# The MLP of a decoder layer as seven half-size products per pair of output tiles

## The chip, the cores and the metric

The kernel runs on one core of a Trainium2 chip. The metric is the device time of one execution in microseconds; the times below are of three runs, and the profile is of one more execution.

## The reference

One inference step of a hybrid decoder layer: RMSNorm, a combined input projection, three token mixers (sparse attention, a gated recurrence, gated linear attention), a gated merge, an output projection and a residual; then RMSNorm, an MLP and a residual; then a final RMSNorm. Prompt and sample tokens lie together: 1024 + 32 = 1056 columns. The part that the change touches is

```python
def _mlp(h, w1, w2):
    a = jax.nn.relu(jnp.einsum('btd,df->btf', h, w1))
    return jnp.einsum('btf,fd->btd', a * a, w2)
...
    x = x + _mlp(_rmsnorm(x, lw['norm_mlp_g']), lw['mlp_w1'], lw['mlp_w2'])
```

with 1024 channels and 4096 hidden ones, all in float32. The outputs are the normed tokens and the mixers' caches and states.

## The kernel before

Activations lie transposed: 128 channels on the partitions, 8 such tiles (`KD`), 1056 tokens (`T`) in the free dimension. A float32 matrix is used as two float16 ones, a high part and the rest: a product is high x high, high x low and low x high, so three matmuls for each tile of the contraction and each chunk of tokens.

`norm` (L258) makes `hH` and `hL` from `xT`: VectorE scales a tile (L341, one operand in PSUM), ScalarE copies it to float16 (L300), GpSimd or, for three of the eight, VectorE subtracts (L353, L332). Ahead of it SyncE loads the first four weight tiles (L376), and the first one is split (L380, L384).

`Dense` (L356) is the pipeline of output tiles. A tile of weights, 1024 x 128 in float32 (512 KB), is loaded into one of four slots of `w32` (L393). ScalarE scales it by 64 and writes the high part `wH` (`split_hi`, L406), VectorE writes the rest to `wL` (`split_lo`, L413: one instruction with two inputs in SBUF). `multiply` (L416) runs 8 contraction tiles x 3 parts x 3 chunks of 352 tokens, 72 matmuls, each with a weight load of its own, into three PSUM banks; two sets of banks alternate.

`mlp` (L2225) goes through four groups of 1024 hidden channels. A group has 8 tiles of the first layer and 8 of the second. TensorE's loop over tiles has two tiles in its body (L2265, L2271). Of a first-layer tile VectorE takes max(x, 0) out of PSUM (L2300), ScalarE squares it to float16 (L2283), GpSimd squares it in float32 and subtracts (L2321, L2324). A second-layer tile is added to `xT` by VectorE (L2303). In the last group the new `xT` is squared on ScalarE (L2173) and added up on VectorE (L2180) for the final norm. All order comes from semaphores that each engine waits on in its own program order; SyncE waits until a slot's low split is done (L392).

Elsewhere in the kernel, and used below for prices: `merge` has splits of half-size weight blocks (L2109 on ScalarE, L2134 on VectorE) and subtractions on GpSimd (L2165); `gla` has subtractions of 512 columns on GpSimd (L1991); prompt attention (L1231) is a loop of four turns over a long body on TensorE, in which matmuls of 352 columns (L1129), of scores (L1200) and of values (L1224) lie one behind another.

Of the kernel before, what the change touches and what calls it, by code (L numbers as in the profile page):

```python
# [2224 lines left out]
def mlp(k, dn):  # L2225
# [3 lines left out]
    nc, d, xT, aH, aL = k.nc, k.d, k.xT, k.mH, k.mL  # L2229
    NG = FF // D  # L2230
    assert dn.n == 2 * KD * NG
    hi_made, squared, lo_made = k.sem("mp_ahi"), k.sem("mp_sq"), k.sem("mp_alo")
    xsquared, xadded = k.sem("mp_xsq"), k.sem("mp_xadd")
    with nc.sbuf_tensor("mprelu", [P, 2, T], F32) as relu, nc.sbuf_tensor("mpxsq", [P, 2, T], F32) as xsq, nc.sbuf_tensor("mpsq", [P, T], F32) as sq, nc.Block() as block:

        def groups(eng, body):


            with eng.Fori(0, NG - 1) as g:
                for t in range(2 * KD):  # L2240
                    body(g, t, g * 16 + t)
            for t in range(2 * KD):
                body(NG - 1, t, (NG - 1) * 16 + t)

        def last(i):
            return isinstance(i, int) and i + 1 == dn.n

        @block.sync
        def _(sp):
            def load(g, t, i):  # L2250
                src = w_tile(d['mlp_w1'], g * D + t * P) if t < KD else \
                    d['mlp_w2'][bass.ds(g * D, D), (t - KD) * P:(t - KD + 1) * P].rearrange("(kt p) n -> p kt n", p=P)
                dn.load(sp, i, t % 4, src, first=isinstance(i, int) and i < 4)

            for t in range(2 * KD):
                load(0, t, t)
            with sp.Fori(1, NG) as g:
                for t in range(2 * KD):
                    load(g, t, g * 16 + t)

        @block.tensor
        def _(pe):
            dn.start_pe(pe)
            with pe.Fori(0, NG) as g:
                with pe.Fori(0, KD // 2) as j:  # L2265
                    for u in range(2):
                        dn.multiply(pe, g * 16 + j * 2 + u, u, k.hH, k.hL)

                dn.multiply(pe, g * 16 + KD, 0, aH, aL, ready=lambda pe, kt: pe.wait_ge(lo_made, g * 8 + (kt + 3)))
                dn.multiply(pe, g * 16 + KD + 1, 1, aH, aL)  # L2270
                with pe.Fori(1, KD // 2) as j:  # L2271
                    for u in range(2):
                        dn.multiply(pe, g * 16 + j * 2 + (KD + u), u, aH, aL)

        @block.scalar
        def _(act):
            def tile(g, t, i):
                if not last(i):
                    nxt = (t + 1) % 16
                    dn.split_hi(act, i + 1, nxt % 4, g * 4 + (t + 1) // 4)  # L2280
                if t < KD:
                    act.wait_ge(dn.evacuated, i + 3)
                    nc.scalar.activation(aH[:, t, :], relu[:, t % 2, :], ACT.Square).then_inc(hi_made, 1)  # L2283
                elif isinstance(i, int):
                    act.wait_ge(dn.evacuated, i + 3)
                    square(k, act, t - KD, xsq, xsquared, xadded)
# [4 lines left out]
        @block.vector
        def _(dve):
            def tile(g, t, i):
                if not last(i):
                    dn.split_lo(dve, i + 1, (t + 1) % 4)
                dn.wait_tile(dve, i)
                ps = dense_out(k.ps, t % 2)
                if t < KD:
                    dve.wait_ge(lo_made, g * 8 + (t + 1))
                    ins = nc.vector.tensor_scalar(cols3(relu[:, t % 2, :]), ps, 1 / WS, 0.0, ALU.mult, ALU.max)  # L2300
                else:
                    dve.wait_ge(dn.evacuated, i + 2)
                    ins = nc.vector.scalar_tensor_tensor(cols3(xT[:, t - KD, :]), ps, 1 / WS, cols3(xT[:, t - KD, :]), ALU.mult, ALU.add)  # L2303
                ins.then_inc(dn.evacuated, 1)
                if isinstance(i, int) and t >= KD + 2:
                    add_square(k, dve, t - KD - 1, xsq, xsquared, xadded)
# [4 lines left out]
            add_square(k, dve, KD - 1, xsq, xsquared, xadded)

        @block.gpsimd
        def _(pool):
            pool.sem_inc(lo_made, 2)
            with pool.Fori(0, NG) as g:
                for t in range(KD):
                    n = g * 8 + t
                    pool.wait_ge(dn.evacuated, g * 16 + (t + 3))
                    pool.wait_ge(lo_made, n + 2)  # L2320
                    nc.gpsimd.tensor_tensor(sq[:, :], relu[:, t % 2, :], relu[:, t % 2, :], ALU.mult).then_inc(squared, 1)  # L2321
                    pool.wait_ge(squared, n + 1)
                    pool.wait_ge(hi_made, n + 1)
# [201 lines left out]
```

## Time and profile before

| | |
|---|---|
| median of 3 runs | 2421.88 us |
| lowest, highest | 2419.75, 2430.71 us |
| the profiled execution | 2421.98 us |
| its span | 2420.4 us |
| granted TensorE clock, mean | 0.939 |

How to read it. An engine's busy time is the union of its instructions' times; a share of the span is an average over stages. A matmul's duration reaches past the start of the next one, so TensorE's pace is read from the starts. "Idle before" is the time in which the engine had nothing running ahead of an instruction, with what ended it. PEclk is the granted TensorE clock: 1.00 is 2.4 GHz, 0.50 is 1.2 GHz. The MLP stage lies between 1700 and 2391 us of the span.

### The profile page before, as it was taken

The page shows a single profiled execution, that of the slowest core. Times are in us where ns is not written, and L with a number is a line of the kernel's source. Part 1 is how long each engine was busy: PE and PEld are TensorE (multiplying, and loading weights), DVE is VectorE, ACT ScalarE, POOL GpSimd, SP SyncE. Part 2 cuts the span into 40 slices and gives each one's busy share as a digit, 9 for nine tenths or more (in the row PEclk, how much of TensorE's full clock was granted, in tenths as well). Part 3 has the DMA queues.
Part 4 walks back from the last instruction along what each step waited for, and adds up shares of the span by engine and source line. Part 5 has one row for each costly group of instructions (what it writes and reads, how often), then busy time and mean ns, then how long its engine had stood idle before and what let it go on. Part 6 is the DMA issues. An engine that isn't in the chain of part 4 may idle for free. (4 is left out here: it accounts for less than half of the span.)

```text
span 2420.4 us, 37774 instructions
## 1 busy us (share of the span) xinstructions
PE 2147.9 (89%) x14280; PEld 1437.8 (59%) x14280; DVE 863.1 (36%) x1637; ACT 701.1 (29%) x1285; POOL 330.9 (14%) x245
## 2 busy tenths in 40 slices
PE   4889966798998989989499969896999999999998
PEld 2445634576776667655366646564566666666666
DVE  4211141554544445454633444524222221221223
ACT  5112221343443434424333224312110110211212
POOL 4200022300000000000101111101430420510410
PEclk7998978899999999989799989997999999999999
DMA  6421442111111111131110024421111111111111
GB/s 210 115 69 49 149 122 66 53 46 37 54 36 55 36 37 54 37 84 35 28 44 9 21 98 138 136 107 35 52 47 49 50 46 52 44 51 52 43 35 72
DMA packets 191808, 154.45 MB, mean 64 GB/s; under 512 B 9200, under 2 KB 178310, under 8 KB 191370
## 3 DMA queue, kind: packets, MB, share of 16 engines
q1 hardware_dynamic: 182250, 140.01, 19.0%
q0 software_dynamic: 4640, 10.60, 1.6%
q10 hardware_dynamic: 4800, 2.30, 0.3%
q8 instruction: 70, 1.15, 0.2%
q14 instruction: 48, 0.39, 0.1%
HBM read 125.71 MB, written 31.33 MB: 65 GB/s over the span
## 5 line engine op out<-in xcount | busy, mean ns | idle before, releaser
L426 PE MATMUL ps<-hH,wH 128*128 128x352 f16 x1536 | 319.2, 317 | 47.7 <-ACTq L399 27.8
L426 PE MATMUL ps<-hL,wH 128*128 128x352 f16 x1536 | 318.0, 317 | 0.0
L426 PE MATMUL ps<-hH,wL 128*128 128x352 f16 x1536 | 317.2, 316 | 0.0
L413 DVE SCALAR_TENSOR_TENSOR wL<-w,wH 128x1024 f16<-128x1024 f32 x98 | 120.0, 1225 | 324.4 <-ACT wH L406 310.3
L426 PEld LDWEIGHTS ps<-hH,wH 128*128 128x128 f16 x1536 | 151.7, 99 | 134.0 <-issue 49.2
L426 PE MATMUL ps<-mH,wH 128*128 128x352 f16 x960 | 196.4, 314 | 9.5 <-DVEq L399 8.1
L426 PEld LDWEIGHTS ps<-hL,wH 128*128 128x128 f16 x1536 | 152.3, 99 | 82.4
L426 PEld LDWEIGHTS ps<-hH,wL 128*128 128x128 f16 x1536 | 151.8, 99 | 81.7
L426 PE MATMUL ps<-mL,wH 128*128 128x352 f16 x960 | 196.4, 314 | 0.0
L426 PE MATMUL ps<-mH,wL 128*128 128x352 f16 x960 | 196.0, 313 | 0.0
L1252 ACT COPY oL<-ps 128x512 f32<-128x512 f32 (+7 forms) x256 | 103.0, 402 | 297.2 <-PE ps L1211 297.2
L1129 PE MATMUL ps<-hH,wH 128*128 128x352 f16 x576 | 183.4, 318 | 5.2 <-ACT cmpT L1141 4.6
L1129 PE MATMUL ps<-hL,wH 128*128 128x352 f16 x576 | 182.5, 317 | 0.0
L1129 PE MATMUL ps<-hH,wL 128*128 128x352 f16 x576 | 182.4, 317 | 0.0
L406 ACT ACTIVATE wH<-w 128x1024 f16<-128x1024 f32 x98 | 102.6, 1047 | 247.1 <-PE ps L426 225.4
L1224 PEld LDWEIGHTS ps<-vN,oL 128*128 128x128 f32 x1056 | 132.9, 192 | 9.3 <-issue 3.1
L1224 PE MATMUL ps<-vN,oL 128*128 128x64 f32 x1056 | 132.7, 269 | 2.3 <-DVE oacc L1341 1.9
L426 PEld LDWEIGHTS ps<-mH,wH 128*128 128x128 f16 x960 | 94.0, 98 | 59.6 <-DVE wL L384 8.4
L2303 DVE SCALAR_TENSOR_TENSOR xT<-ps,xT 128x1056 f32<-128x1056 f32 x32 | 40.2, 1257 | 245.0 <-PE ps L426 245.0
L426 PEld LDWEIGHTS ps<-mL,wH 128*128 128x128 f16 x960 | 94.2, 98 | 49.8
L1211 PE MATMUL ps<-cst,oL 128*128 128x128 f32 (+7 forms) x592 | 110.8, 280 | 14.6 <-ACT oL L1252 14.6
L426 PEld LDWEIGHTS ps<-mH,wL 128*128 128x128 f16 x960 | 94.1, 98 | 49.7
(411 smaller groups left out, 2910.3 us busy)
## 6 DMA issues: line engine op xcount, KB each, us to landing
w<-in_mlp_w SPq DMA_DIRECT2D x64, 512.0 KB, 4.0
w<-in_w_in SPq DMA_DIRECT2D x32, 512.0 KB, 3.9
gw<-in_w_in SPq DMA_DIRECT2D x26, 512.0 KB, 4.7
gates<-cmpT SPq DMA_DIRECT2D x24, 528.0 KB, 3.0
mgsg<-gates SPq DMA_DIRECT2D x24, 528.0 KB, 4.3
mgw<-in_w_branch SPq DMA_DIRECT2D x24, 256.0 KB, 2.8
xTd<-xT SPq DMA_DIRECT2D x1, 4224.0 KB, 13.8
xT<-xTd SPq DMA_DIRECT2D x1, 4224.0 KB, 13.7
```

Source lines behind the costliest of these rows:

```text
L406: self.k.nc.scalar.activation(self.k.wH[:, slot % 2, :, :], self.k.w32[:, slot, :, :], ACT.Copy, scale=WS).then_inc(self.hi, 1)
L413: self.k.nc.vector.scalar_tensor_tensor(self.k.wL[:, slot % 2, :, :], self.k.w32[:, slot, :, :], WS, self.k.wH[:, slot % 2, :, :], ALU.mul ...
L426: ins = nc.tensor.matmul(k.ps[:, 3 * parity + c, 0:CH], w[:, kt, :], x[:, kt, c * CH:(c + 1) * CH], start=(kt == 0 and x is inH and w is w ...
L1129: ins = nc.tensor.matmul(k.ps[:, D_BANK + unit % 2, 0:CH], w[:, n % 2, kt, :], x[:, kt, c * CH:(c + 1) * CH], start=(kt == 0 and w is k.wH ...
L1211: ins = nc.tensor.transpose(k.ps[0:n, T_BANK, u * P:(u + 1) * P], prob[:, j % 3, (a + u) * P:(a + u) * P + n], k.c('ident'))
L1224: ins = nc.tensor.matmul(k.ps[:, O_BANK, 0:DH], probT[0:n, j % 3, u, :], v, start=(u == 0), stop=(u == len(tiles) - 1))
L1252: copy(probT[0:n, j % 3, a:a + len(tiles), :].rearrange("p u n -> p (u n)"), k.ps[0:n, T_BANK, 0:w]).then_inc(out, 1)
L2303: ins = nc.vector.scalar_tensor_tensor(cols3(xT[:, t - KD, :]), ps, 1 / WS, cols3(xT[:, t - KD, :]), ALU.mult, ALU.add)
```

## The change

The MLP takes its output tiles in 32 pairs: 4 groups (`GROUP` = 8 pairs) of 4 first-layer and 4 second-layer pairs. For a pair, the weights are a matrix of 2 x 2 blocks, A11 to A22 (128 outputs x 512 of the contraction), and the activations B11 to B22 (512 of the contraction x 528 tokens). Instead of eight block products there are seven, P1 to P7, of A11, A12, A22 and of four sums of A blocks with B11, B21, B22 and four sums T1 to T4 of B blocks; the four output blocks are sums of the seven. A product is 4 contraction tiles x 3 parts x 2 chunks of 264 tokens, 24 matmuls.

`Wino` takes the place of `Dense` there: four buffers of half-size split weights in a ring (`ring`), the same four slots of `w32`. GpSimd forms the four sums of weight blocks of the next pair (`sums`), in place in `w32` but for one; ScalarE and VectorE split seven half-size blocks a pair, three products ahead (`split(p + 3)`). PSUM holds four products in two banks each. P1 and P5 are copied out by ScalarE, the others are combined on VectorE. In a first-layer pair, VectorE makes max(x, 0) * x of four output blocks in one instruction each, GpSimd adds the copy of P5 to two of them and forms the T blocks for the second layer; ScalarE writes the high halves of the seven blocks, VectorE the low halves of the three B blocks, GpSimd those of the four T blocks. In a second-layer pair, GpSimd adds six block terms to `xT` and VectorE three.

`norm_wino` takes the place of the second `norm`: it writes the scaled tiles in float32, splits B11 and B21 only, and forms T1. The other block sums of h, their splits and the first weight sums stand at the start of `mlp`. TensorE's loop has one group of 56 products as its body, four turns; the other engines' programs are written out for all 224 products.

```diff
+UNITS = ('B11', 'B21', 'B22', 'T1', 'T2', 'T3', 'T4')
+FACTOR = {'P1': 'B11', 'P2': 'B21', 'P3': 'B22', 'P4': 'T4', 'P5': 'T1', 'P6': 'T2', 'P7': 'T3'}
...
+ORDER = ('P1', 'P2', 'P6', 'P7', 'P4', 'P5', 'P3')
...
+    def ring(self, p):
+        r = p % 4
+        return tuple(w[:, r // 2, r % 2 * 4:r % 2 * 4 + 4, :] for w in (self.k.wH, self.k.wL))
...
+            for kt in range(KD):
+                nc.vector.scalar_tensor_tensor(cols3(nxt.x[kt // 4][:, kt % 4, :]), cols3(xT[:, kt, :]), k.vec[:, gcol + kt:gcol + kt + 1],
+                                               dense_out(k.ps, 0), ALU.mult, ALU.mult).then_inc(scaled, 1)
+            dve.wait_ge(scaled, KD)
+            tt(nxt.spare[0], nxt.x[0][:, :, HT:T], nxt.x[0][:, :, 0:HT], ALU.subtract)
+            for p in range(2):
+                dve.wait_ge(nxt.hi, p + 1)
+                nc.vector.scalar_tensor_tensor(nxt.ring(p)[1], nxt.quarter(0, 1, p + 1), WS, nxt.ring(p)[0],
+                                               ALU.mult, ALU.subtract).then_inc(nxt.lo, 1)
...
+            def product(p, g, g0):
+
+                n, q = seq[p]
+                u, first = FACTOR[q], first_layer(n)
+                rel = lambda per, value: g * per + value - g0 * per if isinstance(g, int) else g * per + value
+                pe.wait_ge(wn.lo, rel(PER, p + 1))
+                m, r = (n, ORDER[ORDER.index(q) - 4]) if ORDER.index(q) >= 4 else (n - 1, ORDER[ORDER.index(q) + 3])
+                if r in ('P1', 'P5'):
+                    pe.wait_ge(copied, rel(2 * GROUP, copied_at(m, r)))
+                else:
+                    pe.wait_ge(evac, rel(5 * GROUP, evac_at(m, r)))
+                if first and u in H_ORDER:
+                    pe.wait_ge(h_lo, H_ORDER.index(u) + 1)
+                wH, wL = wn.ring(p)
+                xH, xL = (wn.h if first else wn.a)[u]
+                for kt in range(4):
+                    if n % GROUP == FIRST and kt in (0, 2, 3):
+                        made = n - FIRST + max(kt, 1)
+                        if u[0] == 'B':
+                            pe.wait_ge(b_lo, rel(3 * FIRST, b_at(made, u)))
+                        else:
+                            pe.wait_ge(t_lo, rel(4 * FIRST, t_at(made, u)))
+                    for w, x in ((wH, xH), (wH, xL), (wL, xH)):
+                        for c in range(2):
+                            ins = nc.tensor.matmul(k.ps[:, 2 * (p % 4) + c, 0:HC], w[:, kt, :], x[:, kt, c * HC:(c + 1) * HC],
+                                                   start=(kt == 0 and w is wH and x is xH), stop=(kt == 3 and w is wL))
+                ins.then_inc(mult, 1)
+
+            with pe.Fori(0, NG) as g:
+                for p in range(PER):
+                    product(p, g, 0)
...
+            def split(p):
+                n, q = seq[p]
+                if p >= 4:
+                    act.wait_ge(mult, p - 3)
+                if q in ('P1', 'P2'):
+                    wn.wait_tile(act, n, 1)
+                elif q == 'P4':
+                    wn.wait_tile(act, n, 2)
+                else:
+                    act.wait_ge(summed, summed_at(n, q))
+                nc.scalar.activation(wn.ring(p)[0], weight(n, q), ACT.Copy, scale=WS).then_inc(wn.hi, 1)
...
+            split(2)
+            h_high('T2')
+            for p, (n, q) in enumerate(seq):
+                for u in H_BEFORE.get(p, ()):
+                    h_high(u)
+                if p + 3 < N:
+                    split(p + 3)
+                if first_layer(n) and q == 'P6':
+                    a_high(n, 'B11')
+                if first_layer(n) and q == 'P5':
+                    a_high(n, 'B21')
+                if n and first_layer(n - 1):
+                    for u in {'P1': ('T2',), 'P2': ('B22', 'T3'), 'P7': ('T4', 'T1')}.get(q, ()):
+                        a_high(n - 1, u)
+                if n > PAIRS - FIRST and q in ('P2', 'P6'):
+                    square_x(n - 1, ('P2', 'P6').index(q))
+                if q in ('P1', 'P5'):
+                    copy_out(p, n, q)
...
+            tt(hx['T2'], hx['B22'], hx['T1'], ALU.subtract).then_inc(h_made, 1)
+            split(2)
+            h_low('T2')
+            for p, (n, q) in enumerate(seq):
+                for u in H_BEFORE.get(p, ()):
+                    h_low(u)
+                if p + 3 < N:
+                    split(p + 3)
+                if n > PAIRS - FIRST and q in ('P7', 'P5'):
+                    add_square(2 * (n % GROUP - FIRST) - 2 + ('P7', 'P5').index(q))
+                if n and first_layer(n - 1) and q == 'P6':
+                    b_low(n - 1, 'B22')
+                if q in ('P2', 'P6', 'P7', 'P4', 'P3'):
+                    out(p, n, q)
+                if first_layer(n):
+                    for u in {'P2': ('B11',), 'P4': ('B21',), 'P3': ('B12', 'B22')}.get(q, ()):
+                        square(n, u)
+                    for u in {'P6': ('B11',), 'P5': ('B21',)}.get(q, ()):
+                        b_low(n, u)
...
+            def sums(n, which):
+                A11, A12, A21, A22 = (wn.quarter(n, i, j) for i in (1, 2) for j in (1, 2))
+                for q in which:
+                    if q == 'P5':
+                        wn.wait_tile(pool, n, 1)
+                        wn.wait_tile(pool, n, 2)
+                        if n:
+                            pool.wait_ge(wn.lo, pos[n - 1, 'P5'] + 1)
+                        ins = tt(s1[:, :, :], A21, A22, ALU.add)
+                    else:
+                        pool.wait_ge(summed, summed_at(n, q) - 1)
+                    if q == 'P7':
+                        ins = tt(A21, A11, A21, ALU.subtract)
+                    elif q == 'P6':
+                        pool.wait_ge(wn.lo, pos[n, 'P1'] + 1)
+                        ins = tt(A11, s1[:, :, :], A11, ALU.subtract)
+                    elif q == 'P3':
+                        pool.wait_ge(wn.lo, pos[n, 'P2'] + 1)
+                        ins = tt(A12, A12, A11, ALU.subtract)
+                    ins.then_inc(summed, 1)
+
+            sums(0, ('P5', 'P7', 'P6', 'P3'))
+            tt(hx['T3'], hx['B22'], hx['B12'], ALU.subtract).then_inc(h_shared, 1)
+            pool.wait_ge(h_made, 1)
+            tt(hx['T4'], hx['B21'], hx['T2'], ALU.subtract).then_inc(h_shared, 1)
...
+            for n in range(PAIRS):
+                if not first_layer(n):
+                    pool.wait_ge(copied, copied_at(n, 'P1'))
+                    pool.wait_ge(evac, evac_at(n, 'P2'))
+                    x_add(n, '11+1', one)
+                    pool.wait_ge(evac, evac_at(n, 'P6'))
+                    x_add(n, '12+2', c12)
+                    pool.wait_ge(evac, evac_at(n, 'P7'))
+                    x_add(n, '21+3', c22)
+                    x_add(n, '22+3', c22)
+                    if n + 1 < PAIRS:
+                        sums(n + 1, ('P5', 'P7', 'P6'))
+                    pool.wait_ge(copied, copied_at(n, 'P5'))
+                    pool.wait_ge(x_added, x_added_at(n, '22+3'))
+                    x_add(n, '12+5', five)
+                    x_add(n, '22+5', five)
+                    if n + 1 < PAIRS:
+                        sums(n + 1, ('P3',))
+                    continue
+                sums(n + 1, ('P5', 'P7', 'P6'))
+                pool.wait_ge(copied, copied_at(n, 'P5'))
+                pool.wait_ge(evac, evac_at(n, 'P4'))
+                tt(c12, c12, five, ALU.add).then_inc(joined, 1)
+                tt(c22, c22, five, ALU.add).then_inc(joined, 1)
+                sums(n + 1, ('P3',))
+                pool.wait_ge(joined, joined_at(n, 'B22'))
+                pool.wait_ge(squared, squared_at(n, 'B12'))
+                tt(five, c12, c11, ALU.subtract).then_inc(t_made, 1)
+                pool.wait_ge(squared, squared_at(n, 'B22'))
+                pool.wait_ge(t_made, t_made_at(n, 'T1'))
+                tt(t2, c22, five, ALU.subtract).then_inc(t_made, 1)
+                tt(t3, c22, c12, ALU.subtract).then_inc(t_made, 1)
+                t_low(n, 'T2')
+                t_low(n, 'T3')
+                pool.wait_ge(b_lo, b_at(n, 'B21'))
+                tt(c21, c21, t2, ALU.subtract).then_inc(t_made, 1)
+                t_low(n, 'T4')
+                t_low(n, 'T1')
...
-            mp = Dense(k, "mp", 2 * FF // P, ahead=[w_tile(d['mlp_w1'], i * P) for i in range(4)])
-            norm(k, "n2", VG2, mp)
+            mp = Wino(k, "mp")
+            norm_wino(k, VG2, mp)
```

## Rows read from the trace of the kernel before

**Rows 1.** The page's first part: busy time, share, instructions of each engine.

```profile
PE 2147.9 (89%) x14280; PEld 1437.8 (59%) x14280; DVE 863.1 (36%) x1637; ACT 701.1 (29%) x1285; POOL 330.9 (14%) x245
```

**Rows 2.** Windows: length, busy (count) of PE, PEld, DVE, ACT, POOL, PEclk, DMA, GB/s.

```profile
1720.00:2000.00 280.00, 280.00 (x1879) 183.66 (x1877) 63.52 (x52) 42.07 (x41) 77.76 (x31) 1.00 0.17 51
```

**Rows 3.** Timeline, TensorE in the MLP: start, length, instruction, count, idle before.

```profile
1700.24 1.04 PE L426 MATMUL ps<-hH,wH 128*128 128x352 f16 x3 [19.93 <-DVEq L399]
...
1704.60 1.08 PE L426 MATMUL ps<-hH,wL 128*128 128x352 f16 x3
1705.48 1.00 PE L426 MATMUL ps<-hH,wH 128*128 128x352 f16 x3
...
1707.21 0.61 PE L426 MATMUL ps<-hH,wH 128*128 128x352 f16 x3
...
1721.97 0.61 PE L426 MATMUL ps<-hH,wH 128*128 128x352 f16 x3
...
2390.09 0.61 PE L426 MATMUL ps<-mH,wL 128*128 128x352 f16 x3
```

**Rows 4.** Timeline, TensorE in prompt attention: matmuls of 4 columns.

```profile
443.19 0.21 PE L1200 MATMUL ps<-kcH,oH 128*128 128x4 f16 x1
443.26 0.17 PE L1200 MATMUL ps<-kcL,oH 128*128 128x4 f16 x1
443.29 0.31 PE L1129 MATMUL ps<-hH,wH 128*128 128x352 f16 x1
```

**Rows 5.** Groups of instructions; two lines' durations (ns min/median/max).

```profile
L2321 POOL TENSOR_TENSOR mpsq<-mprelu 128x1056 f32<-128x1056 f32 x32 | 62.3, 1947 | 445.7 <-DVE mprelu L2300 445.7
...
L1991 POOL TENSOR_TENSOR oL<-wL,oH x9: 422/1157/3642, 1369.9 to 1418.2; 128x512 f16<-128x512 f32 x8, 128x128 f16<-128x128 f32 x1
...
L2134 DVE SCALAR_TENSOR_TENSOR mgwL<-mgw,mgwH x24: 674/684/2376, 1424.6 to 1557.7; 128x512 f16<-128x512 f32 x24
...
L2303 DVE SCALAR_TENSOR_TENSOR xT<-ps,xT 128x1056 f32<-128x1056 f32 x32 | 40.2, 1257 | 245.0 <-PE ps L426 245.0
...
L2109 ACT ACTIVATE mgwH<-mgw 128x512 f16<-128x512 f32 x24 | 15.1, 627 | 38.8 <-PE ps L2099 26.4 <-DMA mgw<-in_w_branch 12.0
```

**Rows 6.** Timeline, VectorE and GpSimd side by side, in the MLP and in merge.

```profile
1749.78 1.23 DVE L413 SCALAR_TENSOR_TENSOR wL<-w,wH 128x1024 f16<-128x1024 f32 x1 [2.10 <-ACT wH L406]
1749.87 3.18 POOL L2324 TENSOR_TENSOR mL<-mpsq,mH 128x1056 f16<-128x1056 f32 x1
...
1447.78 2.19 POOL L2165 TENSOR_TENSOR mL<-mgacc,mH 128x1056 f32 x1 [29.19 <-ACT mH L2120]
1448.14 2.38 DVE L2134 SCALAR_TENSOR_TENSOR mgwL<-mgw,mgwH 128x512 f16<-128x512 f32 x1 [1.76 <-ACT mgwH L2109]
```

**Rows 7.** Timeline, the norm ahead of the MLP: first scaling, last subtraction.

```profile
1680.35 3.76 DVE L341 SCALAR_TENSOR_TENSOR n2tmp<-xT,vec,ps 128x1056 f32<-128x1056 f32 x3 [3.98 <-PE ps L290]
...
1696.93 2.18 POOL L353 TENSOR_TENSOR hL<-n2tmp,hH 128x1056 f16<-128x1056 f32 x1 [0.21 <-ACT hH L300]
```

**Rows 8.** Attention's loop: a group, TensorE's waits (total, times, longest), a return.

```profile
L1129 PE MATMUL ps<-hH,wH 128*128 128x352 f16 x576 | 183.4, 318 | 5.2 <-ACT cmpT L1141 4.6
...
PE ps L1200 <- issue: 13.1, 3, 4.5
...
588.82 0.18 PE L1200 MATMUL ps<-kcH,oH 128*128 128x4 f16 x1 [4.09 <-issue]
```

**Rows 9.** Windows after the MLP: length, PE busy (count), PEclk, DMA, GB/s.

```profile
2394.00:2396.00 2.00, 1.15 (x10) 0.94 0.00 0
...
2400.00:2402.00 2.00, 2.00 (x11) 0.50 0.00 0
2402.00:2404.00 2.00, 2.00 (x17) 0.86 0.36 147
```

**Rows 10.** Timeline, the MLP's end: additions to ssq, the next stage's first matmuls.

```profile
2391.91 2.61 DVE L2180 TENSOR_TENSOR ssq<-ssq,mpxsq 128x1056 f32<-128x1056 f32 x2
...
2394.85 2.93 PE L2345 MATMUL ps<-cst,ssq 128*128 128x1 f32 x18 [4.15 <-PEq L2234]
```

More of the change, by code:

```diff
@@ L2222, in _ @@
             dn.multiply_all(pe, k.mH, k.mL)
[L2225 to L2246, printed above, removed]
+HT = T // 2
@@ new lines, in norm_wino, with part @@
+def norm_wino(k, gcol, nxt):
+    nc, xT = k.nc, k.xT
+    summed, ms_ready, root_ready, step = k.sem("n2_summed"), k.sem("n2_ms"), k.sem("n2_root"), k.sem("n2_step")
+    diag_ready, spread, scaled, hi_ready = k.sem("n2_diag"), k.sem("n2_spread"), k.sem("n2_scaled"), k.sem("n2_hi")
+    NC = NT + 1
+    with nc.sbuf_tensor("n2dg", [P, NC, P], F32) as diag, nc.sbuf_tensor("n2st", [P, 4, 16], F32) as st, nc.Block() as block:
+        ms, root, y, t2 = (st[:, i, 0:NC] for i in range(4))
+        def part(kt):
+            u = 'B11' if kt < 4 else 'B21'
+            return nxt.x[kt // 4][:, kt % 4, 0:HT], nxt.h[u][0][:, kt % 4, :], nxt.h[u][1][:, kt % 4, :]
@@ L2248, in _ @@
         @block.sync
         def _(sp):
[L2250 to L2259, printed above, removed]
+            for n in range(2):
+                for i in range(2):
+                    nxt.load(sp, n, i)
@@ L2261, in _ @@
         @block.tensor
         def _(pe):
[L2263 to L2273, printed above, removed]
+            for t in range(NC):
+                w = P if t < NT else TS
+                ins = nc.tensor.matmul(k.ps[0:w, 7, t:t + 1], k.ssq[:, t * P:t * P + w], k.c('ones')[:, 0:1], start=True, stop=True)
@@ L2275, in _ @@
+            ins.then_inc(summed, 1)
+            pe.wait_ge(diag_ready, 1)
+            for c in range(3):
+                ins = nc.tensor.matmul(k.ps[:, c, 0:CH], k.c('ones'), diag[:, :, :].rearrange("p t n -> p (t n)")[:, c * CH:(c + 1) * CH],
+                                       start=True, stop=True)
+            ins.then_inc(spread, 1)
         @block.scalar
         def _(act):
[L2277 to L2286, printed above, removed]
@@ L2291, in _ @@
         @block.vector
         def _(dve):
[L2293 to L2306, printed above, removed]
@@ L2313, in _ @@
         @block.gpsimd
         def _(pool):
[L2315 to L2323, printed above, removed]
-                    nc.gpsimd.tensor_tensor(aL[:, t, :], sq[:, :], aH[:, t, :], ALU.subtract).then_inc(lo_made, 1)
+            for kt in range(KD):
+                x, hi, lo = part(kt)
+                pool.wait_ge(hi_ready, kt + 1)
+                nc.gpsimd.tensor_tensor(lo, x, hi, ALU.subtract)
```

255 lines of the change are left out of this document (249 added, 6 removed).

## The prediction

> **What bounds the kernel now.** I read the engines' shares first: TensorE is busy for 89% of the span [rows 1]. An average over stages says little, so I cut out the MLP by windows: between 1720 and 2000 us TensorE is busy for 280.00 of 280 us at a granted clock of 1.00, VectorE for 63.5, ScalarE for 42.1 and GpSimd for 77.8 us, DMA is at 0.17 [rows 2]. The timeline gives the stage's ends: the first matmul starts at 1700.24 us, the last group of three at 2390.09 us, so it lasts some 690.5 us [rows 3]. Nothing but TensorE's stream ends late there. Its pitch is 14.76 us over 99 matmuls (1707.21 to 1721.97), 0.1491 us for 352 columns: 352/2.4 GHz is 0.1467, so 0.0024 us is fixed. The 4608 matmuls make 687.0 us; the rest is the start at half clock (0.88 us for three until 1705.5).
>
> **The stream.** The change has 32 x 7 products of 24 matmuls of 264 columns: 5376 matmuls at 0.1100 + 0.0024 = 0.1124 us, 2.70 us a product, 18.9 us a pair, 604.3 us in all: 82.7 us less. That weight loads stay hidden at the shorter pitch is read from the shortest matmuls in the trace: two of 4 columns, each with its own load of 128, start 0.07 us after the one and 0.03 us before the next [rows 4], below 0.1124.
>
> **The port that GpSimd and VectorE share.** Here the change adds most: in a first-layer pair GpSimd has 14 instructions (4 weight sums, 2 joins, 4 block sums, 4 low halves), VectorE 19, ScalarE 16. Prices [rows 5]: GpSimd takes 1.157 us for 512 columns to f16 (median) and 1.947 us for 1056 in f32, so about 1.04 for a weight sum, 1.07 for a block sum, 1.18 for a low half. VectorE takes 0.684 us for 512 and 1.257 for 1056, so 0.70 for 528; ScalarE 0.627 for 512, about 0.63 for 528. Alone, none fills 18.9 us: 15.3, 13.3, 10 us.
>
> But they don't run beside each other. VectorE's split (two SBUF inputs) starts at 1749.78 and ends at 1751.01; GpSimd's subtraction, issued at 1749.87, takes 3.18 us, where the like one takes 2.18 [rows 6, 7]. The other way round, a split of 0.68 us takes 2.38 beside a GpSimd subtraction [rows 6]. In each, the loser ends its own time less about 0.14 us after the holder ends (1751.01 to 1753.05 is 2.04; 1449.97 to 1450.52 is 0.55). VectorE's reads of PSUM are not held up: I let these alone run beside GpSimd. Of VectorE's 19, 14 read SBUF twice (7 splits, 4 squares, 3 low halves). At worst each of the 28 hands over: 13.3 us for GpSimd + 14 x 0.555 = 21.1 us, already over 18.9.
>
> I laid the three engines' instructions of one pair out in program order, the waiting one taking the port next, time zero at the end of the pair before. GpSimd's last weight sum ends at 1.3; PSUM copy of P3 on VectorE 0.2 to 0.9; squares until 1.85 and 2.55; T1 3.5; low split of P7 4.0; T2 4.9; then ScalarE, queued behind T2: its high half 5.55, copy of P1 6.15, split of P4 6.8; low halves of T2 7.2, P4's weights 7.8, T3 9.3; square B11 9.9; T4 10.8; P5's weights 11.35; low T4 13.1; low B11 13.65; low T1 14.7; P3's weights 15.25; then alternately the next pair's sum for P5 16.15, weights of P1 16.7, sum for P7 17.6, square B21 18.15, sum for P6 19.05, weights of P2 19.6, join 20.5, low B21 21.05, join 21.95, weights of P6 22.5. P3 is copied from 22.5 on instead of 0.2: a pair takes 22.3 us of the chain, against 18.9 on TensorE.
>
> Who waits: product P3 needs its weights at 16.2, so the first such pair has 1.0 us to spare. A group of four first-layer pairs starts fresh (its first pair has no block sums of a pair before). Pair 1: no stall. Pair 2: 15.25 + 22.3 against 18.9 + 16.2, 2.45 us. Pair 3: 22.2 - 18.9 = 3.3 us. Pair 4, the first of the second layer, needs T2 of pair 3 in its third product at 7.4: it comes at 66.7 + 7.2 = 73.9, TensorE is there at 62.45 + 7.4 = 69.85: 4.05 us. The weights of P6 of pair 5, behind GpSimd's additions to x: 0.6 us. Then second-layer pairs have 10 GpSimd and 7 colliding VectorE instructions, some 14 us, and catch up. So 10.4 us a group, 41.6 us for four. By the schedule's error (a pair at 21 or 24 us instead of 22.3) it is 27 to 63 us; zero if the port doesn't decide.
>
> **TensorE's loop.** Before, a turn of the inner loop is 144 matmuls. After, it is 56 products, 1344 matmuls, four turns, three returns. The one long loop of the trace, attention's, has at least 432 matmuls a turn (three groups like L1129's 576 over four turns [rows 8]): at three places, its returns by their number, TensorE waits 13.1 us for nothing that the profile shows, 4.09 us in the one I looked at [rows 8]. I take 4.3 us a return. A gap of 4.15 us also costs the clock: behind the one at the MLP's end it falls to 0.50 just before 2396 us and is back past 2402 [rows 9, 10], some 6 us at half speed, 3 us lost. Three returns: 3 x 7.3 = 22 us; the bound below is nothing, above 26. The Trainium skill's "Runtime: NRT & Kernel Launch", section "Instruction fetch mechanics", says that a taken branch to code outside the fetched window stalls for a DMA, and gives TensorE 2,048 instructions; 2 x 1344 are more. The trace agrees by its 4.09 us. If the rule didn't hold here and the gap were attention's own, the sum would be 22 us lower. The same clock loss may follow the 4.05 us stall of pair 4; I take 6 us in all for four, between 0 and 12.
>
> **Start, norm and tail.** The norm's scaling starts at 1680.35 us and its last GpSimd instruction ends at 1699.11 [rows 7]. After: 8 scalings of 1.26 (1690.4), then the block sum T1 of 2112 columns (2.4 us) beside half-size low halves, and two small splits: about 1695.6. 3.5 us less.
> The first pair waits for block sums of h, which nothing covers. From the stage's start: VectorE's T2 2.4; three weight sums on GpSimd 5.35; ScalarE's split 6.05 and T2 high 8.0; GpSimd's T3 (3.7 us, holds the port) 10.5; T2 low 12.75, where P6 can start instead of at 8.7; T4 16.3; T3 low 18.5 and P7's weights 19.2; T4 low 21.6, P4's weights 22.3; T1 and B22 low 28.4, P5's weights 29.1; P3's weights 32.3. P3 ends at 35 to 39 by the clock, against 22.4 for an unhindered first pair with the same cold start: 15 us more (12 to 17).
> At the end two additions to ssq (1.25 us each by the pair of 2.61 [rows 10]) stand behind the last block instead of one, after a shorter copy: 0.7 us.
> At nothing: the transfers. 1 MB per 18.9 us stands against 1 MB per 21.5 now, DMA is at 0.17, and SyncE's waits on the low splits free a slot over half a pair ahead; if that cover went, a pair would wait for a transfer of about 4 us.
>
> **Sum,** against the profiled 2421.98 us (span 2420.4; the runs' median is 2421.88, so nothing to shift): -82.7 stream, -3.5 norm, +15 first pair, +41.6 port, +22 returns, +6 clock, +0.7 tail: -0.9, so 2421 us. With the bounds of the port (-15, +21), the returns (+4), the clock (6 either way) and the start (3) taken as independent, this case's own range is 2404 to 2444.
>
> **Rivals.**
> *The port doesn't decide.* Instructions interleave so that a pair's chain stays under 18.9 us; for it: single engines need at most 15.3. Against: the 28 hand-overs alone make 21.1. Then port and clock terms go: 2421 - 47.6 = 2373 us.
> *The returns are free.* Attention's gaps may be its own data; DMA was crowded there, in the MLP it is not. Then 2421 - 22 = 2399 us.
> *Slower: the port takes whole instructions.* If each of the 28 pays its full time after a hand-over, without the 0.14 us overlapped, or the wakes between engines cost as much, a pair takes 22.3 + 3 = 25.3 us. It decides from 24 us on. A group then stalls for 3 x 3 us more: +36, 2457 us. For it: I priced wakes at 0.05 to 0.15 us, and 49 instructions a pair wait on each other. Against: the overlap in both directions [rows 6].
> *The change doesn't do what it says:* if the shorter matmuls still took 0.149 us, 5376 would make 802 us and the kernel 2618. Rows 4 speak against it.
>
> **Chances.** Forecast 0.40, port free 0.12, returns free 0.18, whole instructions 0.28, no shorter pitch 0.02. The measurement tells about 0.5%, 12 us, from no change. Faster: 0.05 + 0.12 + 0.14 = 0.31. Same: 0.30 + 0.04 + 0.02 = 0.36. Slower: 0.05 + 0.26 + 0.02 = 0.33. The range takes in free returns and whole instructions, and leaves out the free port and the long pitch: 2385 to 2460.
>
> **What would show it.** Groups of three matmuls 0.337 us apart in the MLP. TensorE idle by 2 to 4 us in first-layer pairs, before P3 (released by VectorE's split) and in the first second-layer pair (by GpSimd's low half of T2), none in later ones. GpSimd medians of f32 sums above 1.1 us. Three gaps of about 4 us, released by nothing, a quarter of the stage apart, with clock 0.5 behind each. A first pair of about 35 us. It is wrong if first-layer pairs come at 19 us, or if the second layer stalls too: then the order of waits, not the port, decides.

## The result and the profile after

The changed kernel takes 2435.51 us (median of nine executions, 2433.86 to 2445.26) against 2422.50 for the kernel before on the same chips: a ratio of 1.0056 with a 95% interval of 1.0041 to 1.0071. The forecast was no change, -0.9 us; it came out 13 us slower, inside the range but past what a measurement tells from no change. One of the nine, that of 2445.26 us, shows a mean granted clock of 0.941, the others 0.933 to 0.935. The profiled executions are 2434.61 and 2421.98 us, 12.6 apart; all sums below are made against these.

The page's first part, as in [rows 1]: more matmuls in less busy time, and GpSimd busy for more than twice as long.

```profile
PE 2086.6 (86%) x15048; PEld 1513.3 (62%) x15048; DVE 1220.2 (50%) x2009; ACT 837.5 (34%) x1594; POOL 759.1 (31%) x570
```

The same window as [rows 2], and one of 20 us behind each of the four waits for T2 that are read below (length, busy and count of PE, PEld, DVE, ACT, POOL, clock, DMA share, GB/s). TensorE, which left no gap here before, is now idle for 34 of 280 us; GpSimd is at 233 instead of 78 us, VectorE at 214 instead of 64.

```profile
1720.00:2000.00 280.00, 245.48 (x2077) 204.17 (x2075) 214.39 (x210) 97.35 (x169) 233.50 (x155) 0.96 0.17 50
1817.89:1837.89 20.00, 20.00 (x158) 16.53 (x159) 11.48 (x13) 7.26 (x13) 18.74 (x14) 0.88 0.18 53
1989.39:2009.39 20.00, 20.00 (x161) 16.68 (x162) 11.63 (x13) 7.29 (x13) 18.73 (x14) 0.90 0.18 53
2160.86:2180.86 20.00, 20.00 (x164) 16.57 (x165) 11.35 (x13) 7.16 (x13) 18.75 (x14) 0.92 0.19 54
2331.85:2351.85 20.00, 19.86 (x164) 16.52 (x164) 11.63 (x13) 6.92 (x13) 18.74 (x14) 0.93 0.18 53
```

TensorE's timeline from its first matmul in the MLP: the waits of the first pair (7.52 before P6, 1.98 before P7, 3.64 before P5), the start of its P3 (1733.14) and of pair 1 (1736.21), P3 of pair 1 (1754.34), the wait for T2's low half inside P6 of the first pair of the second layer (5.20), the five waits of one first-layer pair (before P6, P7, P4, P5 and P3), and the three returns of the loop (1890.22, 2061.64, 2232.66), the last with the pitch behind it. The second return is put down to VectorE, but e4_unrolled, below, has no wait at that place without the loop.

```profile
1696.42 0.62 PE L2477 MATMUL ps<-hH,wH 128*128 128x264 f16 x2 [15.69 <-DVEq L2564]
1711.13 0.60 PE L2477 MATMUL ps<-hL,wH 128*128 128x264 f16 x2 [7.52 <-DVE oH L2573]
1718.55 0.39 PE L2477 MATMUL ps<-hL,wH 128*128 128x264 f16 x2 [1.98 <-DVE wL L2569]
1727.91 0.60 PE L2477 MATMUL ps<-hH,wH 128*128 128x264 f16 x2 [3.64 <-DVE wL L2569]
...
1733.14 0.65 PE L2477 MATMUL ps<-hH,wH 128*128 128x264 f16 x2
...
1736.21 0.39 PE L2477 MATMUL ps<-hH,wH 128*128 128x264 f16 x2
...
1754.34 0.39 PE L2477 MATMUL ps<-hH,wH 128*128 128x264 f16 x2 [0.97 <-DVE wL L2569]
...
1817.89 0.62 PE L2477 MATMUL ps<-oL,wH 128*128 128x264 f16 x2 [5.20 <-POOL mL L2694]
...
1890.22 0.40 PE L2477 MATMUL ps<-hH,wH 128*128 128x264 f16 x2 [1.69 <-issue]
...
1949.69 0.38 PE L2477 MATMUL ps<-hH,wH 128*128 128x264 f16 x2 [0.97 <-DVE wL L2569]
1958.23 0.39 PE L2477 MATMUL ps<-hL,wH 128*128 128x264 f16 x2 [0.28 <-DVE wL L2569]
1962.22 0.39 PE L2477 MATMUL ps<-hL,wH 128*128 128x264 f16 x2 [1.13 <-DVE wL L2569]
1966.33 0.39 PE L2477 MATMUL ps<-hL,wH 128*128 128x264 f16 x2 [1.25 <-DVE wL L2569]
1969.66 0.39 PE L2477 MATMUL ps<-hH,wH 128*128 128x264 f16 x2 [0.47 <-DVE wL L2569]
1973.49 0.38 PE L2477 MATMUL ps<-hH,wH 128*128 128x264 f16 x2 [0.97 <-DVE wL L2569]
...
1989.39 0.62 PE L2477 MATMUL ps<-oL,wH 128*128 128x264 f16 x2 [5.20 <-POOL mL L2694]
...
2061.64 0.40 PE L2477 MATMUL ps<-hH,wH 128*128 128x264 f16 x2 [2.01 <-DVE wL L2569]
...
2232.66 0.40 PE L2477 MATMUL ps<-hH,wH 128*128 128x264 f16 x2 [1.80 <-issue]
2232.89 0.39 PE L2477 MATMUL ps<-hL,wH 128*128 128x264 f16 x2
2233.11 0.39 PE L2477 MATMUL ps<-hH,wL 128*128 128x264 f16 x2
```

Two things are read from it. A first-layer pair takes 23.80 us (P3 to P3, 1949.69 to 1973.49) where its matmuls need 18.9. And a group of eight pairs, from one T2 stall to the next, takes 171.5 us (1817.89 to 1989.39) where its 56 products need 151.1. GpSimd's timeline through that pair shows that nearly every sum takes 1.6 to 1.8 us.

```profile
1950.68 1.60 POOL L2678 TENSOR_TENSOR w<-w 128x512 f32<-128x512 f32 x1
1952.36 1.62 POOL L2681 TENSOR_TENSOR w<-mps,w 128x512 f32<-128x512 f32 x1
1954.10 1.59 POOL L2722 TENSOR_TENSOR mpc<-mpc 128x528 f32<-128x528 f32 x1
1955.65 1.76 POOL L2723 TENSOR_TENSOR mpc<-mpc 128x528 f32<-128x528 f32 x1
1957.37 1.71 POOL L2684 TENSOR_TENSOR w<-w 128x512 f32<-128x512 f32 x1
...
1963.10 1.30 POOL L2731 TENSOR_TENSOR mpc<-mpc 128x528 f32<-128x528 f32 x1
```

Two lines' durations over the run (ns min, median, max) give the price without company: T3 is formed while VectorE waits for ScalarE, and takes 1.30 us every time, where the sum used 1.07; VectorE's split takes 0.67 alone and up to 1.79 beside GpSimd.

```profile
L2731 POOL TENSOR_TENSOR mpc<-mpc x16: 1292/1299/1303, 1743.9 to 2329.4; 128x528 f32<-128x528 f32 x16
...
L2569 DVE SCALAR_TENSOR_TENSOR wL<-w,wH x190: 674/1176/1790, 1703.1 to 2392.4; 128x512 f16<-128x512 f32 x190
```

### The profile page after: what moved, and what is told of

Read it like the earlier page. It is cut to its first block and busy times, and to the rows that moved or that the text cites. A ratio compares the mean times of both kernels' runs of the same rounds, so it can differ in the third digit from the quotient of the medians.

```text
span 2433.0 us, 40961 instructions
## 1 busy us (share of the span) xinstructions
PE 2086.6 (86%) x15048; PEld 1513.3 (62%) x15048; DVE 1220.2 (50%) x2009; ACT 837.5 (34%) x1594; POOL 759.1 (31%) x570
## 5 line engine op out<-in xcount | busy, mean ns | idle before, releaser
L2569 DVE SCALAR_TENSOR_TENSOR wL<-w,wH 128x512 f16<-128x512 f32 x190 | 245.1, 1294 | 128.8 <-ACT wH L2499 128.8
L1129 PE MATMUL ps<-hH,wH 128*128 128x352 f16 x576 | 184.2, 320 | 5.1 <-ACT cmpT L1141 4.6
L426 PE MATMUL ps<-hH,wH 128*128 128x352 f16 x768 | 160.8, 319 | 27.8 <-ACTq L399 27.8
L1129 PE MATMUL ps<-hL,wH 128*128 128x352 f16 x576 | 183.4, 318 | 0.0
L1129 PE MATMUL ps<-hH,wL 128*128 128x352 f16 x576 | 183.1, 318 | 0.0
L2477 PE MATMUL ps<-oL,wH 128*128 128x264 f16 x768 | 152.3, 281 | 22.0 <-POOL mL L2694 20.8
L2499 ACT ACTIVATE wH<-w 128x512 f16<-128x512 f32 x190 | 114.7, 624 | 160.7 <-PE ps L2477 96.9
L426 PE MATMUL ps<-hL,wH 128*128 128x352 f16 x768 | 160.2, 318 | 0.0
L426 PE MATMUL ps<-hH,wL 128*128 128x352 f16 x768 | 159.9, 318 | 0.0
L2698 POOL TENSOR_TENSOR xT<-xT,mpc 128x528 f32<-128x528 f32 x96 | 145.5, 1536 | 31.2 <-DVE xT L2594 16.4
L2477 PE MATMUL ps<-oL,wL 128*128 128x264 f16 x768 | 151.8, 280 | 0.0
L2477 PE MATMUL ps<-oH,wH 128*128 128x264 f16 x768 | 151.3, 279 | 0.0
L2477 PE MATMUL ps<-hH,wH 128*128 128x264 f16 x512 | 101.4, 280 | 38.9 <-DVE wL L2569 19.8
```

The lines of the kernel that those rows point to most:

```text
L426: ins = nc.tensor.matmul(k.ps[:, 3 * parity + c, 0:CH], w[:, kt, :], x[:, kt, c * CH:(c + 1) * CH], start=(kt == 0 and x is inH and w is w ...
L1129: ins = nc.tensor.matmul(k.ps[:, D_BANK + unit % 2, 0:CH], w[:, n % 2, kt, :], x[:, kt, c * CH:(c + 1) * CH], start=(kt == 0 and w is k.wH ...
L2477: ins = nc.tensor.matmul(k.ps[:, 2 * (p % 4) + c, 0:HC], w[:, kt, :], x[:, kt, c * HC:(c + 1) * HC], start=(kt == 0 and w is wH and x is x ...
L2499: nc.scalar.activation(wn.ring(p)[0], weight(n, q), ACT.Copy, scale=WS).then_inc(wn.hi, 1)
L2569: stt(wn.ring(p)[1], weight(n, q), WS, wn.ring(p)[0], ALU.mult, ALU.subtract).then_inc(wn.lo, 1)
L2698: tt(x, x, other, ALU.add).then_inc(x_added, 1)
```

## The experiments

e5_lean, e6_lean_start and e7_lean_unrolled are medians of four executions, the other runs are single ones.

**Is it the port?** The prediction calls "the port", and the texts below "the shared side of SBUF", what makes a GpSimd instruction and a VectorE instruction with two inputs in SBUF wait for each other. In e1_off_port most of VectorE's instructions with two SBUF inputs take the second one from PSUM, so that the kernel no longer computes the MLP:

```diff
-                stt(wn.ring(p)[1], weight(n, q), WS, wn.ring(p)[0], ALU.mult, ALU.subtract).then_inc(wn.lo, 1)
...
+                    stt(wn.ring(p)[1], weight(n, q), WS, spare(p, P), ALU.mult, ALU.is_ge).then_inc(wn.lo, 1)
...
-                stt(c, c, 0.0, c, ALU.max, ALU.mult).then_inc(squared, 1)
+                stt(four(c), four(c), 0.0, spare(pos[n, {'B11': 'P2', 'B21': 'P4'}.get(u, 'P3')], 132), ALU.max, ALU.is_ge).then_inc(squared, 1)
```

> The changed kernel, but VectorE's low splits of weights (from the fifth product on), its squares and its low half of B11 take their second input from PSUM instead of SBUF (a comparison with a PSUM bank that is theirs at that moment), so the numbers differ and the instruction count, the order and every wait stay. Theory A, the shared port sets the first-layer pair: colliding VectorE instructions fall from 14 to 2 a pair, GpSimd's 14 alone take about 17.5 us, below TensorE's 18.9, so a pair comes at 18.9 to 19.3 us instead of 23.8, the wait for T2 falls from 5.2 us to below 1, and the kernel comes to 2350 to 2370 us. Theory B, the order of waits and the wakes between the engines set it: VectorE's queue is as long as before, the pair stays at 23 to 24 us and the kernel at 2425 to 2437 us.

Measured: 2365.49 us, 69 under the kernel after. A first-layer pair takes 18.9 us, a group 153.8. TensorE's waits in the MLP (total, times, longest), in after and then in e1, and e1's VectorE splits (busy, mean ns): the waits on low halves of weights are gone but for two in the first pair, T2 comes 0.9 us late at most, and a split takes 0.68 us each time.

```profile
PE ps L2477 <- DVE wL L2569: 44.2, 52, 3.6
PE ps L2477 <- POOL mL L2694: 20.8, 4, 5.2
```

```profile
PE ps L2477 <- DVE wL L2578: 3.6, 1, 3.6
PE ps L2477 <- POOL mL L2706: 2.7, 4, 0.9
PE ps L2477 <- DVE wL L2576: 2.0, 1, 2.0
```

```profile
L2578 DVE SCALAR_TENSOR_TENSOR wL<-w,ps 128x512 f16<-128x512 f32 x188 | 127.9, 682 | 173.7 <-ACT wH L2499 173.7
```

So VectorE and GpSimd holding each other up costs some 69 us, most of T2's lateness and the clock behind it included. The number of instructions, their order and their waits are unchanged, so the chains by themselves, theory B, don't make the stalls.

**Is it GpSimd's price?** In e2_same_tile each f32 sum that GpSimd makes for the pairs adds one tile to itself, so that the sums are left out but not their instructions:

```diff
-                        ins = tt(s1[:, :, :], A21, A22, ALU.add)
+                        ins = tt(s1[:, :, :], A21, A21, ALU.add)
...
-                tt(five, c12, c11, ALU.subtract).then_inc(t_made, 1)
+                tt(five, c12, c12, ALU.add).then_inc(t_made, 1)
```

> The changed kernel, but each f32 sum on GpSimd (weight sums, joins, block sums, additions to x) adds one tile to itself instead of combining two; the numbers differ, the count and the waits stay. Theory A1, the step of the prediction that failed is the price of an f32 sum, taken from an instruction that reads one tile twice: the sums fall from 1.27 to 1.30 us uncontended to 1.04 to 1.07, a first-layer pair from 23.8 to about 22.3 us, the stalls of a group from 16 to about 10 us, the kernel to 2405 to 2415 us. Theory A2, the price does not depend on the tile but on the stage (other traffic): the sums stay at 1.27 and the kernel at 2430 to 2437 us.

Measured: 2401.66 us. The wait for T2 falls from 5.2 to 3.5 us, the waits on weights from 52 to 29:

```profile
PE ps L2477 <- DVE wL L2569: 25.4, 29, 3.1
PE ps L2477 <- POOL mL L2694: 14.0, 4, 3.5
```

T3's sum, alone in both kernels, takes 1.06 us here, where it takes 1.30 in after:

```profile
L2731 POOL TENSOR_TENSOR mpc<-mpc x16: 1059/1060/1066, 1738.5 to 2297.5; 128x528 f32<-128x528 f32 x16
```

A first-layer pair takes 21.7 us, and a group loses 8.5 to 9.2 us to the port, where the prediction had 22.3 and 10.4. The time is 3 us under theory A1's range; 2.6 us of the gain stand before the MLP, whose first matmul comes at 1693.80 instead of 1696.42. With the price that the prediction used, the kernel is about as fast as the prediction says once its returns are set right: 2421 - 16 (below) = 2405.

**The prices by themselves.** e3_prices is the kernel before with a stage of single instructions behind it:

```diff
+            for w in (512, 528, T):
...
+                    run(tt(o[:, 0, 0:w], a[:, 0, 0:w], a[:, 0, 0:w], ALU.mult))
...
+                    run(tt(o[:, 0, 0:w], a[:, 0, 0:w], a[:, 1, 0:w], ALU.subtract))
```

> The kernel before with a stage of its own behind the final norm: GpSimd alone on 512, 528 and 1056 columns, twice each: one f32 tile times itself, plus itself, two f32 tiles multiplied, two subtracted, f32 minus f16 to f16; then 20 subtractions of 528 beside 20 VectorE splits of 512 (two SBUF inputs), 20 beside VectorE with the second input in PSUM, then 20 VectorE splits alone. Theory A1: one tile 1.04 to 1.07 us at 512 and 528, two tiles 1.26 to 1.30, about 2.4 at 1056, f32 minus f16 1.16 to 1.18. Theory A2: one tile and two tiles cost the same here. By the port: beside the splits a GpSimd instruction takes 1.27 - 0.14 + 0.55, about 1.7 us, a split about 1.8; beside the PSUM form both keep their own times (1.28 and 0.70).

Groups of GpSimd's instructions (busy, mean ns): L2436 reads one tile twice, as [rows 5]'s L2321 does; L2442 reads two; L2444 subtracts a float16 tile.

```profile
L2436 POOL TENSOR_TENSOR pro<-pra 128x528 f32<-128x528 f32 x2 | 2.1, 1067 | 0.2
...
L2442 POOL TENSOR_TENSOR pro<-pra 128x528 f32<-128x528 f32 x2 | 2.6, 1296 | 0.2
L2444 POOL TENSOR_TENSOR prl<-pra,prh 128x528 f16<-128x528 f32 x2 | 2.4, 1183 | 0.2
...
L2436 POOL TENSOR_TENSOR pro<-pra 128x1056 f32<-128x1056 f32 x2 | 3.9, 1947 | 0.2
L2442 POOL TENSOR_TENSOR pro<-pra 128x1056 f32<-128x1056 f32 x2 | 4.8, 2407 | 0.2
```

The subtraction comes out as priced (1.18), the f32 sum of two tiles does not: 1.296 instead of 1.07, or 1.262 at 512 columns instead of 1.04. Multiplying or subtracting makes no difference. Beside each other, twenty of the sums and twenty of VectorE's splits run in turn, 1.71 us for one of each (34.17 / 20), 1.296 + 0.684 - 0.27: a hand-over hides 0.14 us of the waiting instruction, as the prediction took it. With the split's second input in PSUM neither is held up (1.298 and 0.687).

**The returns.** e4_unrolled writes out TensorE's loop:

```diff
-            with pe.Fori(0, NG) as g:
+            for g in range(NG):
```

> The changed kernel with TensorE's loop of four turns written out, so that nothing returns. By the prediction's price, 4.3 us of waiting and 3 us of clock a return, the kernel gets 22 us faster, 2413 us. By the trace of the changed kernel, gaps of about 1.7 to 2.0 us at three places and a clock that stays at 1.00 there, it gets 5 to 6 us faster, 2430 us.

Measured: 2439.12 us, and a group, from one T2 wait to the next, takes 169.9 us instead of 171.5: 1.6 us a return, near what the trace of after shows, and not 7.3. The MLP by itself, from its first matmul to its last, is 4.1 us shorter, a little less than the 5 to 6 expected from the trace.

```profile
1827.06 0.62 PE L2477 MATMUL ps<-oL,wH 128*128 128x264 f16 x2 [5.36 <-POOL mL L2694]
...
1996.91 0.62 PE L2477 MATMUL ps<-oL,wH 128*128 128x264 f16 x2 [5.37 <-POOL mL L2694]
```

That the whole is longer comes from the first stage, far ahead of the loop: its transposes take 1.12 us for four instead of 0.66, and the next stage starts 9.7 us late. The granted clock reads 1.00 there, so the profile does not say why. It is probably not the written-out loop: e4's mean clock of 0.941 is that of after's execution of 2445.26 us, which has the loop, and e7_lean_unrolled, with the same loop as e4, does not have it in four executions (mean clock 0.935 to 0.937).

**What the weight sums cost, and whether VectorE should make them.** e8_sums_dve moves the four weight sums of a pair to VectorE, e9_no_sums cuts them to 8 columns:

```diff
+                if n + 1 < PAIRS:
+                    which = {'P4': ('P5', 'P7'), 'P5': ('P6',), 'P3': ('P3',)}.get(q, ())
+                    if which:
+                        sums(dve, tt, n + 1, which)
```

```diff
+                if n:
+                    A11, A12, A21, A22, s1v = (a[:, :, 0:2] for a in (A11, A12, A21, A22, s1v))
```

> The kernel after with one move: the four weight sums of pairs 1 to 31 are formed by VectorE instead of GpSimd. Theory A (shared side): a pair of the first layer gives 4 x 1.14 us back and takes 4 x 0.555, 23.4 - 2.3 = 21.1 us against TensorE's 18.9, so about half of the 16.3 us of stalls of a group goes and some of its clock loss: 2395 to 2412 us. Theory B (GpSimd's slowness does not matter as such, VectorE's in-order queue does, which now carries 17.5 us of work in 18.9): 2430 or more.

> The kernel after with the four weight sums of pairs 1 to 31 cut from 512 columns to 8 (the products then run on nearly raw blocks, so the numbers that come out are not the MLP's): GpSimd has 10 long instructions in a pair of the first layer instead of 14, VectorE's 14 stay. Theory A (the sum of what both hold of SBUF's shared side): 23.4 - 4 x 1.05 = 19.2 us against TensorE's 18.9, so the stalls on weight halves in a group, 10.9 us, fall to 1 to 3, the T2 wait stays at 3.5 to 5.2: 2385 to 2402 us. Theory C (a pair is VectorE's own queue, 14 x 0.69 + 5 x 0.70 = 13.2 us, and about 1.0 us more for each instruction of GpSimd that it meets, as the 24.8 us pairs of e8_sums_dve suggest, where the shared sum gave 21.1): with 10 to meet up to 23.4 us, a gain of under a third of the stalls: 2415 to 2430.

e8 measured 2450.08 us, e9 2391.41. In e9 the group falls to 160.1 us, so the weight sums cost 11.4 of the 20.4 us of loss in a group. The time lies in theory A's range and far from theory C's. A pair takes 21.0 us (1930.47 to 1951.50), where A's sum gave 19.2; the four short sums, which it put at nothing, take 1.7 us together. The wait for T2 falls to 2.85 us, which A had at 3.5 to 5.2.

```profile
1930.47 0.39 PE L2477 MATMUL ps<-hH,wH 128*128 128x264 f16 x2 [0.97 <-DVE wL L2569]
...
1951.50 0.39 PE L2477 MATMUL ps<-hH,wH 128*128 128x264 f16 x2 [0.96 <-DVE wL L2569]
```

Moving the sums to the faster engine makes the kernel slower all the same. Windows of one first-layer pair, of after and then of e8 (columns as above):

```profile
1949.69:1973.49 23.80, 19.70 (x169) 16.08 (x170) 20.82 (x20) 8.92 (x16) 21.52 (x15) 1.00 0.15 45
```

```profile
2117.89:2142.69 24.80, 19.70 (x168) 16.05 (x168) 22.71 (x23) 8.93 (x17) 16.04 (x11) 1.00 0.15 43
```

In after both engines are in use nearly throughout; VectorE's one long wait, 2.88 us, is for a high half that ScalarE writes late, queued behind T2's, and no run moves it. In e8 GpSimd is idle for 8.8 us of the pair, mostly for copies by ScalarE and squares by VectorE, and VectorE, with 23 instructions in one queue, is busy for 22.71 of 24.8. Theory A's 21.1 us is what both would hold in turn if neither were ever idle; here it was only a lower bound. The time is theory B's; that VectorE's queue is what decides is read from its busy time, and no run shows it by itself.

**A leaner pair.** e5_lean takes instructions off the shared side and moves T1 to T3 from GpSimd to VectorE, e6_lean_start does so in the first pair too, and e7_lean_unrolled adds the edit of e4_unrolled:

```diff
+            def join(p, n):
+                dve.wait_ge(mult, p + 1)
+                dve.wait_ge(evac, evac_at(n, 'P4'))
+                for c in (c12, c22):
+                    stt(cols2(c), bank(p), 1 / WS, cols2(c), ALU.mult, ALU.add).then_inc(joined, 1)
...
+                    nc.scalar.activation(c, c, ACT.Relu).then_inc(positive, 1)
+                    act.wait_ge(positive, squared_act_at(n, u))
+                    nc.scalar.activation(c, c, ACT.Square).then_inc(squared_act, 1)
...
-                tt(c12, c12, five, ALU.add).then_inc(joined, 1)
-                tt(c22, c22, five, ALU.add).then_inc(joined, 1)
```

```diff
             tt(hx['T2'], hx['B22'], hx['T1'], ALU.subtract).then_inc(h_made, 1)
+            tt(hx['T3'], hx['B22'], hx['B12'], ALU.subtract).then_inc(h_shared, 1)
+            h_low('T2')
             split(2)
...
```

> The same result with less on the side that VectorE and GpSimd share: in a pair of the first layer product P5 is added to both blocks by VectorE straight out of PSUM (no copy, no two GpSimd sums), T1 to T3 move from GpSimd to VectorE, the squares of B11 and B21 go to ScalarE, and the square of B22 is made before that of B12. Theory A (the shared side of SBUF sets the pair): GpSimd keeps 5 f32 sums and 4 low halves, 5 x 1.14 + 4 x 1.04 = 9.9 us net of the hand-over, VectorE 15 instructions of two SBUF inputs x 0.555 = 8.3, together 18.2 us against TensorE's 18.9: the 16.3 us of stalls in a group of pairs fall to 1 to 5 and its clock loss with them, so 2434.6 - 4 x (12 to 17.5) = 2365 to 2387 us. Theory B (the stalls are the length of chains and VectorE's own queue, which gets longer here by two instructions): not under 2415.

> e5_lean, and in the first pair T3 and T4 of the normed input are formed by VectorE (2.36 us each by its row for T2) in place of GpSimd (5.08 and 6.76 us), with ScalarE taking T2's high half ahead of the first weight split. After's waits in the first pair are 7.52, 1.98 and 3.64 us and some 4 us of half clock behind them. Theory A expects 6 to 10 us less than e5_lean (first P6 wait under 3 us). Theory B (the wait for the halves of T2 is the five low halves on VectorE, which stay): 0 to 3 us less.

> e6_lean_start with TensorE's loop over the four groups written out. By the prediction's price of a return (4.3 us and 3 us of clock, three times) 22 us less than e6_lean_start; by the gaps of 1.7 to 2.0 us that the trace of after shows, 5 to 6 us less. If the slow first stage of e4_unrolled (its f32 transposes took 1.12 us for four where after's took 0.66, and cost 9.7 us before the attention began) belongs to the longer program and was no accident of that run, it comes back here and the whole is 4 us more than e6_lean_start.

Measured: e5 2385.12 us (ratio to the kernel before 0.985, 0.9834 to 0.9867), e6 2378.86 (0.9831, 0.9812 to 0.985), e7 2371.62 (0.979, 0.9773 to 0.9806). The last is 50 us faster than the kernel before in the same series (2422.06) and 64 faster than the change as made. e5 lands at the slow end of theory A; its edits were not tried one by one. e6 gives 6.3 us more, the low end of A, though the first wait before P6 is still 4.9 us and not under 3. e7 gives 7.2 more, near the trace's price of three returns (5 to 6) and far from the prediction's 22; by groups, 158.5 us in e6 and 156.5 in e7, a return costs 2.0 us. TensorE's waits in e7's MLP:

```profile
PE ps L2483 <- DVE wL L2585: 12.5, 11, 4.8
PE ps L2483 <- POOL mL L2732: 10.3, 4, 2.6
```

The T2 wait, 2.6 us a group, is what is left. With T1 to T3 on VectorE the chain from P3 to T2's low half still has six steps on three engines; no run shortens it.

## Why the prediction was wrong, step by step

The stream was right. Two matmuls start 0.225 us apart (2232.66 to 2232.89), 0.1125 each where 0.1124 was forecast, so 82.2 of the 82.7 us were gained. The norm gave 4.2 us instead of 3.5 (first scaling at 1680.78, first matmul at 1696.42, against 1680.35 and 1700.24 before [rows 3, 7]).

**The step that failed is the price of GpSimd's sums,** "1.947 us for 1056 in f32, so ... 1.04 for a weight sum, 1.07 for a block sum". The row is sound, but it is of an instruction that reads one tile twice, and the ten new sums of a pair read two. e3_prices has both: 1.067 and 1.296 at 528 columns. The difference is small, 0.22 us; it counts for all ten on a resource that was already over TensorE's time. With the measured prices the hand-over sum is 10 x 1.28 + 4 x 1.18 + 14 x 0.69 - 28 x 0.14 = 23.3 us, where the prediction had 21.1, and the pair takes 23.8, where its layout had 22.3. So pairs 2 and 3 lose 4.9 us each and not 2.45 and 3.3, and T2 is 5.4 us late and not 4.05 (for pairs 3 and 4 the prediction reckons with 22.2 instead of its 22.3, which changes little). A group loses some 16.2 us to the port (10.8 on weights, 5.4 on T2) where 10.4 were forecast: 65 us for four instead of 41.6. e2_same_tile, with the lower price put back, brings the 65 down to 35: the layout by hand, at its own prices, was near and a little long. The Trainium skill bears on it: its "GPSIMD Engine Reference", section "Instruction dispatch", says that a two-input loop is limited to some 2.5 cycles an element because both reads share one port; at the 1.2 GHz that it names, that is an estimate of 2.08 ns. The trace agrees: (2407 - 1296) / 528 columns is 2.10 ns a column for two tiles; one tile read twice takes 1.67 ns.

**The price of a return was the other failure,** in the other direction. It was taken from attention's loop, 4.3 us and 3 us of clock; here the gap is 1.7 to 2.0 us, the clock is 1.00 on both sides of it, and by the starts of the products three returns make 6.0 us instead of 22. The rival "the returns are free" was nearer than the forecast, though not right: by groups, e4 and e7 gain 1.6 and 2.0 us for each one removed. The Trainium skill's "Runtime: NRT & Kernel Launch", section "Instruction fetch mechanics", says that a taken branch out of the fetched window stalls. The trace agrees with it in kind. The size of a stall differs by a factor of two between two loops of one kernel, and what sets it wasn't tried; the rival's remark on DMA fits, for the DMA share is 0.40 to 0.52 in windows around attention's three gaps before and 0.01 to 0.02 around these.

**Smaller terms.** The clock behind the four waits for T2: 0.88, 0.90, 0.92 and 0.93 in the windows of 20 us are 2.4, 2.0, 1.6 and 1.4 us, 7.4 in all, where 6 were taken. The first pair: the layout by hand had P5 at 29.1 and P3 at 32.3 us; they start 31.5 and 36.7 us after the stage's first matmul (1727.91 and 1733.14), P5 at half clock for 5.2 us. The pair ends at 39.8 us (1736.21) and not at 35 to 39, 17.4 more than the 22.4 of an unhindered one instead of 15. And pair 1 of the first group was forecast without a stall, but loses 1.9 us before P4, P5 and P3, where pair 1 of the later groups loses 0.5 to 0.6; why wasn't tried. At the end, 1.5 us were lost instead of 0.7, 0.8 of them in the gap behind the last matmul (4.92 instead of 4.15 us).

Together: -82.2 stream, -4.2 norm, +17.4 first pair, +1.9 pair 1, +65 port, +7.4 clock, +6.0 returns, +1.5 tail and +0.4 from ahead of the norm make +13.2, against 12.6 measured. The two main errors, +23 us of port and -16 of returns, stood on either side of zero and nearly cancelled: that the forecast missed by only 13 us is luck.

Of the rivals, "the port doesn't decide" is refuted by e1. "The port takes whole instructions" named the right place and nearly the right length (25.3 us a pair against 23.8) for a wrong reason: the 0.14 us of overlap is there in e3, it was the instructions that were longer. Of the forecast's signs, these came: the matmuls' pitch, T2's stall released by GpSimd, f32 sums above 1.1 us, next to no stalls in later second-layer pairs (0 to 0.3 us). These did not: the stalls of a first-layer pair stand before five products, not only before P3, since each low split is late by its own share, and make 4.9 us instead of 2 to 4; the gaps of the returns are half as long and leave the clock alone; the first pair takes 39.8 us, not 35.

## What to carry to other kernels

Price an instruction from a row with the same operands: the same number of distinct tiles, not only the same shape and type. Where GpSimd works beside VectorE instructions with two inputs in SBUF, add up what both hold, with the hand-over, as one queue, and check which engine would ever be idle. That sum was a floor: 23.3 us against 23.8 in after, 21.1 against 24.8 in e8. Moving work to the faster engine can lose, as in e8. What paid, in e5 and as a whole, is to take instructions off the shared side: a sum folded into the read of PSUM, a square on ScalarE.
